# Projection, first block: where the squares of x are written, and the order of square, normed x and remainders

## The chip, the cores and the metric

The kernel runs on one core of one Trainium2 chip. The metric is the device time of one launch in microseconds (us). Before the change it is 2312.03 us, the median of 3 runs (2311.45 to 2313.1).

## The reference, cut to what matters

Two groups of tokens, 1024 latent tokens and 256 context tokens, pass through two layers that share their weights. The part of a layer that matters here is its front:

```python
def rms_norm(x, g):
    xf = x.astype(jnp.float32)
    y = xf * lax.rsqrt(jnp.mean(xf * xf, axis=-1, keepdims=True) + EPS)
    return (y * g.astype(jnp.float32)).astype(x.dtype)
...
    h = rms_norm(x, g_pre) * (1.0 + scale[:, None, :]) + shift[:, None, :]
    z = h @ w_in
```

x has 1280 rows of 1024 values. z has 3104 columns, which are split into the queries, keys and values of an attention with 8 heads (A), of a differential attention (B) and of a gated linear attention (C), and into a gate path. Columns of A are normed by head, and columns of A and B of the latent tokens get a rotary embedding. After the three mixers a gated output projection adds its normed result to x. Everything is float32.

## The kernel before, in words

A hardware loop runs over the two layers. Each layer is a row of blocks: modulation (scale and shift out of a condition vector), projection, gated linear attention, attention, output. What is changed lies in the projection.

**Tiles and numbers.** The 1280 rows are 10 tiles of 128 rows (0 to 9; T is 10). In float32 each product would be slow, so both factors are split into a rounded high part and a remainder (h_hi and h_lo, w_hi and w_lo, in a packed float32 format), and three products are summed: h_hi by w_hi, h_hi by w_lo, h_lo by w_hi. Both h_hi and h_lo hold all 10 tiles, as 8 chunks of 128 by 1280 columns. The columns of w_in come in 7 blocks. The first block has 512 columns, 1024 to 1535 (B's keys and values), and is worked out tile by tile while h itself is made. So in block 0 a use is a tile, and iteration j of the loops below is the same on all engines.

**One tile of h takes these steps.** SP loads x into one of two buffers (`load_x`, L87). ACT squares it, sums the squares along the row in the same instruction and takes the root (`square`, L109). DVE takes the reciprocal and multiplies x by it, into x_normed, of which there is one buffer (`norm_x`, L119). PE transposes it in 8 pieces (`turn`, L126). DVE applies scale and shift to the 8 pieces, out of PSUM into h32, of which there is one buffer (`affine`, L508). ACT rounds h32 into h_hi (`hi_h`, L427). DVE subtracts, h32 minus h_hi, into h_lo (`lo_h`, L518). PE multiplies, 24 matmuls of 512 columns (`product`, L390). ACT copies the sum out of PSUM (`evacuate`, L438). DVE copies half of it and applies the rotary embedding to the other half (for the latent tiles 0 to 7), in 5 instructions (`finish_tile`, L553). SP stores the result to z_scratch (`store_z`, L342).

Before the change the squares themselves, which nobody reads, are written into x_normed. So `square(t)` waits until PE has transposed tile t-1 out of it (semaphore p_turned).

**The order is written out by hand**, and each engine works through its own list strictly in order. In iteration j of block 0 the lists are:

- PE: product of tile j, then turn of tile j+2.
- ACT: evacuate(j), hi_h(j+2), square(j+3). In iteration 0 the high parts of weights 8 to 11 follow.
- DVE: affine(j+2), lo_h(j+2), norm_x(j+3), finish_tile(j-1).
- SP: load_x(j+4), then store_z(j). Loading x for tile t waits until norm_x(t-2) has freed its buffer, and the store waits for finish_tile(j). So the load of x for tile 5 (iteration 1) is in SP's list behind the store of tile 0, that for tile 6 behind the store of tile 1, and so on. Those for tiles 3 and 4 have no store ahead of them.

Ahead of these loops ACT does: high parts of weights 0 to 3, hi_h(0), weight 4, hi_h(1), square(2), weights 5 to 7 (L473 to L480). DVE does: affine(0), lo_h(0), affine(1), lo_h(1), norm_x(2) (L592 to L596). POOL makes all remainders of weights (w_lo, L501) in order, each when its w_hi is there. PE waits for w_lo chunk by chunk in the first product.

Tiles 0 and 1 are squared and normed in the modulation block, by the same helpers (L238, L245, L263 and L279).

Of the kernel before, what the change touches and what calls it, by code (L numbers as in the profile page):

```python
# [21 lines left out]
ACT = mybir.ActivationFunctionType  # L22
# [16 lines left out]
KD = D_MODEL // P  # L39
TS = DEC_SEQ // P  # L40
TP = SEQ // P
T = TS + TP
# [16 lines left out]
def tile_rows(t):  # L59

    return slice(t * P, (t + 1) * P)
# [14 lines left out]
class ProjectionFront:  # L76
# [29 lines left out]
                         self.io["w_in"][bass.ds(self.l, 1), k * P:(k + 1) * P, c0:c0 + cols].rearrange("a p n -> (a p) n")  # L106
                         ).then_inc(s[f"p_w{n % STAGES}"], 16)

    def square(self, act, t):  # L109
        s, ss = self.s, self.ss  # L110
        act.wait_ge(s[f"p_x{t % 2}"], 16 * (t // 2 + 1))
        if t:
            act.wait_ge(s["p_turned"], t)
        act.activation(self.xn[:, :], self.xs[:, t % 2, :], ACT.Square, accum_out=ss[:, 0, t:t + 1]).then_inc(s["p_sq"], 1)
        act.wait_ge(s["p_sq"], t + 1)
        act.activation(ss[:, 1, t:t + 1], ss[:, 0, t:t + 1], ACT.Sqrt, bias=self.per["eps"][:, :],
                       scale=1.0 / D_MODEL).then_inc(s["p_std"], 1)

    def norm_x(self, dve, t):  # L119
        s, ss = self.s, self.ss  # L120
        dve.wait_ge(s["p_std"], t + 1)
        dve.reciprocal(ss[:, 2, t:t + 1], ss[:, 1, t:t + 1]).then_inc(s["p_rstd"], 1)
        dve.wait_ge(s["p_rstd"], t + 1)
        dve.tensor_scalar(self.xn[:, :], self.xs[:, t % 2, :], ss[:, 2, t:t + 1], None, ALU.mult).then_inc(s["p_xn"], 1)

    def turn(self, pe, t):  # L126
# [158 lines left out]
def projection_block(nc, l, io, per, f, s):  # L285

    with ExitStack() as ctx:  # L287
# [4 lines left out]
        h_lo = sb("h_lo", [P, KD, TOK], F32R)  # L292
# [47 lines left out]
        @block.sync  # L340
        def _(sp):
            def store_z(b, t):  # L342
                i = b * T + t
                sp.wait_ge(s["p_zo"], i + 1)
                c0 = BLOCKS[b][1]
                sp.dma_start(Zs[tile_rows(t), c0:c0 + NB], zo[:, i % 3, :]).then_inc(s[f"p_out{i % 3}"], 16)
                if t >= TS:
                    rows = slice((t - TS) * P, (t - TS + 1) * P)
                    outs = {0: (), NB: (("new_a_k", 0, A_KV), ("new_a_v", A_KV * HEAD_DIM, A_KV)),
                            2 * NB: (("new_b_k", 0, B_HEADS), ("new_b_v", B_HEADS * B_V, B_HEADS))}[c0]  # L350
                    for name, c, heads in outs:
                        dst = io[name][bass.ds(l, 1), :, rows, :].rearrange("a h t d -> t (a h) d")
                        sp.dma_start(dst, zo[:, i % 3, c:c + heads * HEAD_DIM].rearrange("t (h d) -> t h d", h=heads)
                                     ).then_inc(s[f"p_new{i % 3}"], 16)

            def store_u(i):
                b, what, j = uses[i]
                q = Z_BLOCKS * T + i - U_USE0
                tb = tok_block(j)
                sp.wait_ge(s["p_ev"], i + 1)  # L360
                r0 = BLOCKS[b][1] - U_COL0 + int(what[1]) * P
                sp.dma_start(Us[r0:r0 + P, tb], zo[:, q % 3, 0:tb.stop - tb.start]).then_inc(s[f"p_out{q % 3}"], 16)

            f.load_x(sp, 2)
            f.load_w(sp, STAGES, KD)
            f.load_x(sp, 3)
            for b, (kind, _, _) in enumerate(BLOCKS):
                for t in range(T):  # L370
                    if b == 0 and t + 4 < T:
                        f.load_x(sp, t + 4)
                    if t == 0:
                        f.load_w(sp, (b + 1) * KD, (b + 1) * KD + (KD if b else STAGES))
                    elif b == 0 and t == T - 4:
                        f.load_w(sp, KD + STAGES, 2 * KD)
                    if kind == "z":
                        store_z(b, t)
                if kind == "u":
                    for i in range(first_use[b], last_use[b] + 1):  # L380
                        store_u(i)

            n = Z_BLOCKS * T + len([u for u in uses if u[1][0] == "u"])
            for i in range(3):
                sp.wait_ge(s[f"p_out{i}"], 16 * len(range(i, n, 3)))
                sp.wait_ge(s[f"p_new{i}"], 16 * new_stores(i, Z_BLOCKS * T))
# [37 lines left out]

        @block.scalar
        def _(act):
            def hi_h(t):  # L427
                act.wait_ge(s["p_h32"], t + 1)
                act.copy(h_hi[:, :, tile_rows(t)], h32[:, :, :]).then_inc(s["p_hhi"], 1)

            def hi_w(n):
                cols = BLOCKS[n // KD][2]
                act.wait_ge(s[f"p_w{n % STAGES}"], 16 * (n // STAGES + 1))
                if n >= RING:
                    free_ring(act, n)
                act.copy(w_hi[:, n % RING, 0:cols], stage[:, n % STAGES, 0:cols]).then_inc(s["p_whi"], 1)  # L436

            def evacuate(i):  # L438
                b, what, j = uses[i]
                act.wait_ge(s["p_acc"], i + 1)  # L440
                acc = zp[i % 4]
                if what == "z":
                    if i >= 3:
                        act.wait_ge(s["p_zo"], i - 2)
                    if BLOCKS[b][1] <= NB:
                        w = (A_HEADS if BLOCKS[b][1] == 0 else A_KV) * HEAD_DIM
                        if i > T:
                            act.wait_ge(s["p_hss"], i - T)
                        act.activation(tm[:, 0, 0:w], acc[:, 0:w], ACT.Square)
                    act.copy(zt[:, i % 3, :], acc[:, :]).then_inc(s["p_ev"], 1)  # L450
                elif what[0] == "u":
                    q = Z_BLOCKS * T + i - U_USE0
                    n = tok_block(j).stop - tok_block(j).start
                    act.wait_ge(s[f"p_out{q % 3}"], 16 * len(range(q % 3, q, 3)))
                    act.activation(zo[:, q % 3, 0:n], acc[:, 0:n], ACT.Silu).then_inc(s["p_ev"], 1)
                elif what == "cv":
                    act.copy(per["cv"][:, j, :], acc[:, 0:2 * P]).then_inc(s["p_ev"], 1)
                else:
                    tb = tok_block(j)
                    rows = 2 * RANK if what == "lr" else P  # L460
                    dst = per["lrT"] if what == "lr" else per["cqT"] if what == "cT0" else per["ckT"]
                    act.copy(dst[0:rows, tb], acc[0:rows, 0:tb.stop - tb.start]).then_inc(s["p_ev"], 1)

            def head_std(i):
                if BLOCKS[i // T][1] > NB:
                    return
                heads = A_HEADS if BLOCKS[i // T][1] == 0 else A_KV
                n = i - T + 1
                act.wait_ge(s["p_hss"], n)
                act.activation(hst[:, i % 2, 1, 0:heads], hst[:, i % 2, 0, 0:heads], ACT.Sqrt, bias=per["eps"][:, :],  # L470
                               scale=1.0 / HEAD_DIM).then_inc(s["p_hstd"], 1)

            for n in range(STAGES):  # L473
                hi_w(n)
            hi_h(0)
            hi_w(4)
            hi_h(1)
            f.square(act, 2)
            for n in range(5, KD):
                hi_w(n)  # L480
            for i, (b, what, j) in enumerate(uses):
                if i == last_use[b] and b + 1 < len(BLOCKS):
                    for k in range(4, KD):
                        hi_w((b + 1) * KD + k)
                evacuate(i)
                if 0 < i <= Z_BLOCKS * T:
                    head_std(i - 1)
                if b == 0 and j + 2 < T:
                    hi_h(j + 2)
                    if j + 3 < T:  # L490
                        f.square(act, j + 3)
                if i == first_use[b] and b + 1 < len(BLOCKS):
                    for k in range(4):
                        hi_w((b + 1) * KD + k)
# [10 lines left out]
        def _(dve):  # L505
# [86 lines left out]
            affine(0)  # L592
            lo_h(0)
            affine(1)
            lo_h(1)
            f.norm_x(dve, 2)  # L596
            for i, (b, what, j) in enumerate(uses):
                if b == 0 and j + 2 < T:
                    affine(j + 2)
                    lo_h(j + 2)  # L600
                    if j + 3 < T:
                        f.norm_x(dve, j + 3)
                if i < Z_BLOCKS * T:
                    head_sums(i)
                if 0 < i <= Z_BLOCKS * T:
                    finish_tile(i - 1)
# [1315 lines left out]
```

## Time and profile before

| what | us |
|---|---|
| time, median of 3 runs (lowest, highest) | 2312.03 (2311.45, 2313.1) |
| the profiled execution's own time | 2315.04 |
| its span, first to last instruction | 2313.2 |
| PE busy (share) | 2099.9 (91%) |
| DVE busy | 1409.4 (61%) |
| ACT busy | 854.5 (37%) |
| POOL busy | 958.6 (41%) |
| mean granted clock of TensorE | 0.959 of full |

Block 0 of the projection runs from 64.66 us to about 144 us of the span in the first layer, and from 1218.28 us to about 1299 us in the second. PE is TensorE, DVE VectorE, ACT ScalarE, POOL GpSimd and SP SyncE, whose list issues the DMAs here. A row of a timeline has the start, the duration, the engine, the line and operation, what is written and read, the count, and in brackets how long the engine was idle ahead of it and who ended that. The recorded durations of matmuls overlap: their ends are modelled.

### The profile page before, as it was taken

The numbers are of one execution on the slowest core, as the hardware profiler recorded it, in microseconds if no ns is written. First come the engines' busy times: TensorE is split into PE (matmuls) and PEld (weight loads), VectorE is DVE, ScalarE is ACT, GpSimd is POOL, SyncE is SP. The second block draws the span as 40 slices with busy tenths as digits, with TensorE's granted clock in tenths as the row PEclk, the third lists the DMA queues.
The fourth block names the chain that finished last, engine by engine and source line by source line (L and its number), as shares of the span: only waits on it lengthen the run. The fifth ranks groups of instructions, "written<-read, shape, count | busy, mean of one in ns | idle before, by whom it ended". The sixth has DMA issues, their size and how long they took to land. (4 is left out here: it accounts for less than half of the span.)

```text
span 2313.2 us, 28623 instructions
## 1 busy us (share of the span) xinstructions
PE 2099.9 (91%) x10525; PEld 1474.2 (64%) x10525; DVE 1409.4 (61%) x2322; ACT 854.5 (37%) x1760; POOL 958.6 (41%) x512
## 2 busy tenths in 40 slices
PE   3799999898999999979837999998989999999798
PEld 1578898665555555537716788986655555555386
DVE  1668300296788788876516673003967887888774
ACT  1432221333555555442124322214335555554421
POOL 0211111243888888840002111112438888887400
PEclk9999999798999999999969999998989999999899
DMA  7342221201111110024363322212011111100243
GB/s 276 105 123 87 73 64 58 49 2 43 20 20 26 27 20 19 14 88 131 108 263 109 117 91 69 64 60 48 2 43 20 20 26 27 20 19 14 101 120 107
DMA packets 188757, 155.74 MB, mean 67 GB/s; under 512 B 125181, under 2 KB 150209, under 8 KB 186561
## 3 DMA queue, kind: packets, MB, share of 16 engines
q1 hardware_dynamic: 185424, 153.35, 22.0%
q8 instruction: 86, 1.41, 0.3%
q10 hardware_dynamic: 3184, 0.47, 0.1%
q14 instruction: 63, 0.51, 0.1%
HBM read 115.37 MB, written 38.42 MB: 66 GB/s over the span
## 5 line engine op out<-in xcount | busy, mean ns | idle before, releaser
L1159 POOL TENSOR_TENSOR prob_sums<-prob_sums,probs 128x1024 f32<-128x1024 f32 x246 | 586.8, 2385 | 72.7 <-ACT probs L1324 44.5
L1324 ACT ACTIVATE probs<-scores 128x512 f32<-128x512 f32 x672 | 360.8, 603 | 374.5 <-PE scores L1219 159.0
L501 POOL TENSOR_TENSOR w_lo<-w_stage,w_hi 128x512 fp32r<-128x512 f32 (+1 forms) x112 | 134.5, 1232 | 824.2 <-ACT w_hi L436 824.2
L1390 DVE TENSOR_REDUCE neg_max_parts<-work 128x1 f32<-128x512 f32 (+1 forms) x640 | 396.1, 684 | 68.2 <-PE work L1197 62.8
L403 PE MATMUL z_acc<-w_hi,h_hi 128*128 128x512 f32 (+1 forms) x640 | 237.7, 371 | 11.7 <-DVE h_lo L520 8.9
L403 PE MATMUL z_acc<-w_lo,h_hi 128*128 128x512 f32 (+1 forms) x640 | 234.9, 367 | 0.0
L403 PE MATMUL z_acc<-w_hi,h_lo 128*128 128x512 f32 (+1 forms) x640 | 234.7, 367 | 0.0
L825 DVE MEMSET k_stackB<- 128x24 f32 (+1 forms) x4 | 0.9, 218 | 346.6 <-PEq L287 346.6
L403 PE MATMUL z_acc<-h_hi,w_lo 128*128 128x512 f32 (+1 forms) x528 | 187.0, 354 | 0.0
L403 PE MATMUL z_acc<-h_hi,w_hi 128*128 128x512 f32 (+1 forms) x528 | 186.9, 354 | 0.0
L403 PE MATMUL z_acc<-h_lo,w_hi 128*128 128x512 f32 (+1 forms) x528 | 186.7, 354 | 0.0
L1422 DVE RECIPROCAL recip_sums<-work 128x512 f32<-128x512 f32 x32 | 107.4, 3358 | 79.8 <-PE work L1250 79.8
L1233 PE MATMUL att_out<-probs,vB 128*64 128x512 f32 x640 | 154.3, 602 | 0.6 <-DVE oa L1401 0.6
L1233 PE MATMUL att_out<-probs,vA 128*64 128x512 f32 x640 | 154.2, 603 | 0.0
L1156 POOL TENSOR_TENSOR prob_sums<-probs 128x1024 f32<-128x1024 f32 x32 | 76.5, 2390 | 181.2 <-ACT probs L1324 181.2
L1216 PE MATMUL scores<-qTA,kTA 128*128 128x512 f32 (+1 forms) x352 | 143.1, 409 | 2.8 <-ACT probs L1324 1.7
L403 PEld LDWEIGHTS z_acc<-w_hi,h_hi 128*128 128x128 f32 x640 | 122.6, 192 | 33.8 <-DVE h_lo L520 9.9
L1217 PE MATMUL scores<-qT2A,kTA 128*128 128x512 f32 (+1 forms) x352 | 135.8, 388 | 0.0
L403 PEld LDWEIGHTS z_acc<-w_hi,h_lo 128*128 128x128 f32 x640 | 122.5, 191 | 19.9
L403 PEld LDWEIGHTS z_acc<-w_lo,h_hi 128*128 128x128 f32 x640 | 122.6, 192 | 18.4
L1197 PE MATMUL work<-kTA,qTA 128*128 128x512 f32 (+1 forms) x416 | 126.0, 398 | 7.8 <-DVE qTA L1376 3.9
L1219 PE MATMUL scores<-qT2B,kTB 128*128 128x512 f32 (+1 forms) x352 | 121.1, 417 | 8.0 <-ACT probs L1324 8.0
(244 smaller groups left out, 3781.6 us busy)
## 6 DMA issues: line engine op xcount, KB each, us to landing
w_stage<-in_w_in SPq DMA_DIRECT2D x96, 256.0 KB, 3.0
mod_w<-in_w_mod SPq DMA_DIRECT2D x16, 1024.0 KB, 14.2
z_scratch<-z_out SPq DMA_DIRECT2D x60, 256.0 KB, 2.0
cv<-u_scratch SPq DMA_DIRECT2D x20, 512.0 KB, 6.3
mod_w<-in_w_mod SPq DMA_DIRECT2D x16, 512.0 KB, 21.1
u_scratch<-z_out SPq DMA_DIRECT2D x32, 256.0 KB, 2.0
out_y_sample<-y_tiles SPq DMA_DIRECT2D x16, 512.0 KB, 5.1
q_rawA<-z_scratch SPq DMA_DIRECT2D x16, 320.0 KB, 4.0
```

The lines of the kernel that those rows point to most:

```text
L403: mm = pe.matmul(acc, w_ap if w_first else h_ap, h_ap if w_first else w_ap, start=(k == 0 and q == 0), stop=(k == KD - 1 and q == 2))
L501: pool.tensor_tensor(w_lo[:, n % RING, 0:cols], stage[:, n % STAGES, 0:cols], w_hi[:, n % RING, 0:cols].bitcast(F32), ALU.subtract).then_i ...
L1156: ins = pool.tensor_tensor(a, pr[:, (n - 1) % NPB, :], pr[:, n % NPB, :], ALU.add)
L1159: ins = pool.tensor_tensor(a, a, pr[:, n % NPB, :], ALU.add)
L1197: mm = pe.matmul(bank[:, x * SEQ:x * SEQ + n], qT[u][0:rows, tile_rows(t)], kT[u][0:rows, k0:k0 + n], start=True, stop=True)
L1216: pe.matmul(out, kT[u][:, keys], qT[u][:, q], start=True, stop=False)
L1217: mm = pe.matmul(out, kT2[:, keys], qT2[u][:, q], start=False, stop=True)
L1219: mm = pe.matmul(out, kT[u][:, keys], qT2[u][:, q], start=True, stop=True)
L1233: mm = pe.matmul(ob[rows, :], v[u][:, j, :], probs[:, q], start=(j == 0), stop=(j == KT_S - 1))
L1324: act.activation(pr[:, n % NPB, c * NB:(c + 1) * NB], sc[m % SCORE_BANKS][:, :], ACT.Exp, scale=SCALE[u]).then_inc(s["a_exp"], 1)
L1390: dve.tensor_reduce(dst, src, AX_X, ALU.max, negate=True).then_inc(s["a_wkdve"], 1)
L1422: dve.reciprocal(rs[:, :], wk[sums_use(p) % WORK_BANKS][:, :]).then_inc(s["a_wkdve"], 1)
```

## The change

Three things are changed in block 0, and the same in both layers.

- The squares of tiles 2 to 9 are written to the columns of h_lo that belong to tile 9 (`scratch`), which are free until lo_h(9). Their wait on p_turned is gone from ACT and stands in `norm_x` on DVE instead, ahead of the instruction that writes x_normed. Tiles 0 and 1 still use x_normed.
- On ACT square(j+3) stands ahead of hi_h(j+2), and square(2) ahead of hi_h(1).
- On DVE norm_x(j+3) stands ahead of lo_h(j+2), and norm_x(2) ahead of lo_h(1).

SP's, PE's and POOL's lists are not touched.

```diff
--- before.py
+++ after.py
@@ -106,12 +106,14 @@
                          self.io["w_in"][bass.ds(self.l, 1), k * P:(k + 1) * P, c0:c0 + cols].rearrange("a p n -> (a p) n")
                          ).then_inc(s[f"p_w{n % STAGES}"], 16)
 
-    def square(self, act, t):
+    def square(self, act, t, scratch=None):
         s, ss = self.s, self.ss
         act.wait_ge(s[f"p_x{t % 2}"], 16 * (t // 2 + 1))
-        if t:
-            act.wait_ge(s["p_turned"], t)
-        act.activation(self.xn[:, :], self.xs[:, t % 2, :], ACT.Square, accum_out=ss[:, 0, t:t + 1]).then_inc(s["p_sq"], 1)
+        if scratch is None:
+            scratch = self.xn[:, :].rearrange("p (k c) -> p k c", k=KD)
+            if t:
+                act.wait_ge(s["p_turned"], t)
+        act.activation(scratch, self.xs[:, t % 2, :].rearrange("p (k c) -> p k c", k=KD), ACT.Square, accum_out=ss[:, 0, t:t + 1]).then_inc(s["p_sq"], 1)
         act.wait_ge(s["p_sq"], t + 1)
         act.activation(ss[:, 1, t:t + 1], ss[:, 0, t:t + 1], ACT.Sqrt, bias=self.per["eps"][:, :],
                        scale=1.0 / D_MODEL).then_inc(s["p_std"], 1)
@@ -121,6 +123,8 @@
         dve.wait_ge(s["p_std"], t + 1)
         dve.reciprocal(ss[:, 2, t:t + 1], ss[:, 1, t:t + 1]).then_inc(s["p_rstd"], 1)
         dve.wait_ge(s["p_rstd"], t + 1)
+        if t:
+            dve.wait_ge(s["p_turned"], t)
         dve.tensor_scalar(self.xn[:, :], self.xs[:, t % 2, :], ss[:, 2, t:t + 1], None, ALU.mult).then_inc(s["p_xn"], 1)
 
     def turn(self, pe, t):
@@ -424,6 +428,8 @@
 
         @block.scalar
         def _(act):
+            scratch = h_lo[:, :, tile_rows(T - 1)]
+
             def hi_h(t):
                 act.wait_ge(s["p_h32"], t + 1)
                 act.copy(h_hi[:, :, tile_rows(t)], h32[:, :, :]).then_inc(s["p_hhi"], 1)
@@ -474,8 +480,8 @@
                 hi_w(n)
             hi_h(0)
             hi_w(4)
+            f.square(act, 2, scratch)
             hi_h(1)
-            f.square(act, 2)
             for n in range(5, KD):
                 hi_w(n)
             for i, (b, what, j) in enumerate(uses):
@@ -486,9 +492,9 @@
                 if 0 < i <= Z_BLOCKS * T:
                     head_std(i - 1)
                 if b == 0 and j + 2 < T:
+                    if j + 3 < T:
+                        f.square(act, j + 3, scratch)
                     hi_h(j + 2)
-                    if j + 3 < T:
-                        f.square(act, j + 3)
                 if i == first_use[b] and b + 1 < len(BLOCKS):
                     for k in range(4):
                         hi_w((b + 1) * KD + k)
@@ -592,14 +598,14 @@
             affine(0)
             lo_h(0)
             affine(1)
+            f.norm_x(dve, 2)
             lo_h(1)
-            f.norm_x(dve, 2)
             for i, (b, what, j) in enumerate(uses):
                 if b == 0 and j + 2 < T:
                     affine(j + 2)
-                    lo_h(j + 2)
                     if j + 3 < T:
                         f.norm_x(dve, j + 3)
+                    lo_h(j + 2)
                 if i < Z_BLOCKS * T:
                     head_sums(i)
                 if 0 < i <= Z_BLOCKS * T:
```

## Rows read from the trace of the kernel before

**Rows 1.** PE's waits over the whole span: who waited for whom, total us, times, longest.

```profile
PE h_tr L132 <- DVE x_normed L124: 21.1, 14, 2.0
...
PE z_acc L403 <- DVE h_lo L520: 8.9, 2, 4.5
...
PE z_acc L403 <- POOL w_lo L501: 2.7, 6, 0.8
```

**Rows 2.** Timeline of ACT in block 0, layer 1: tiles 4 and 5, and the last square.

```profile
94.09 1.05 ACT L429 CAST h_hi<-h 128x1024 fp32r<-128x1024 f32 x1 [4.40 <-DVE h L514]
95.59 1.06 ACT L114 ACTIVATE x_normed<-x_tiles 128x1024 f32<-128x1024 f32 x1 [0.45 <-DMA x_tiles<-in_x_sample]
...
96.97 0.57 ACT L450 COPY z_raw<-z_acc 128x512 f32<-128x512 f32 x1
...
129.18 1.06 ACT L114 ACTIVATE x_normed<-x_tiles 128x1024 f32<-128x1024 f32 x1 [0.54 <-DMA x_tiles<-in_x_prompt]
```

**Rows 3.** Timeline of DVE at the same place: remainders, finish_tile, next affine.

```profile
95.17 1.22 DVE L520 TENSOR_TENSOR h_lo<-h,h_hi 128x1024 fp32r<-128x1024 f32 x1 [1.12 <-ACT h_hi L429]
...
97.96 0.28 DVE L585 COPY z_out<-z_raw 128x256 f32<-128x256 f32 x1
...
99.74 2.64 DVE L514 TENSOR_SCALAR h<-h_tr,h_scale,h_shift 128x128 f32<-128x128 f32 x8
```

**Rows 4.** Timeline of SP's queue at the same place.

```profile
100.31 0.34 SPq L94 DMA_DIRECT2D x_tiles<-in_x_sample  x1
```

**Rows 5.** The tile x_tiles, 90 to 135 us: its DMAs' time to landing.

```profile
DMA to landing us min/median/max: 3.5/3.6/3.8
```

**Rows 6.** Timeline of DVE at the end of block 0, layer 1.

```profile
133.34 2.64 DVE L514 TENSOR_SCALAR h<-h_tr,h_scale,h_shift 128x128 f32<-128x128 f32 x8
137.10 1.23 DVE L520 TENSOR_TENSOR h_lo<-h,h_hi 128x1024 fp32r<-128x1024 f32 x1 [1.11 <-ACT h_hi L429]
138.24 0.28 DVE L585 COPY z_out<-z_raw 128x256 f32<-128x256 f32 x1
```

**Rows 7.** Timeline of PE: the first matmul of tile 9, layer 1.

```profile
138.38 0.50 PE L403 MATMUL z_acc<-w_hi,h_hi 128*128 128x512 f32 x1
```

**Rows 8.** Timeline of ACT at the start of block 0, layer 1.

```profile
68.35 1.05 ACT L114 ACTIVATE x_normed<-x_tiles 128x1024 f32<-128x1024 f32 x1
...
69.73 1.64 ACT L436 CAST w_hi<-w_stage 128x512 fp32r<-128x512 f32 x3
```

**Rows 9.** Timeline of PE: transposes of tiles 2 and 3, layer 1.

```profile
75.27 1.04 PE L132 MATMUL h_tr<-ident,x_normed 128*128 128x128 f32 x8
...
82.49 1.09 PE L132 MATMUL h_tr<-ident,x_normed 128*128 128x128 f32 x8 [0.70 <-DVE x_normed L124]
```

**Rows 10.** Timeline of DVE, layer 1: affine of tiles 2 and 3, the first finish_tile.

```profile
76.34 2.65 DVE L514 TENSOR_SCALAR h<-h_tr,h_scale,h_shift 128x128 f32<-128x128 f32 x8 [5.53 <-PE h_tr L132]
...
83.62 2.65 DVE L514 TENSOR_SCALAR h<-h_tr,h_scale,h_shift 128x128 f32<-128x128 f32 x8 [1.19 <-PE h_tr L132]
...
89.64 0.29 DVE L585 COPY z_out<-z_raw 128x256 f32<-128x256 f32 x1
```

**Rows 11.** Timelines of DVE and POOL, layer 1: instructions that overlap.

```profile
62.88 1.72 DVE L520 TENSOR_TENSOR h_lo<-h,h_hi 128x1024 fp32r<-128x1024 f32 x1 [1.11 <-ACT h_hi L429]
...
63.48 2.25 POOL L501 TENSOR_TENSOR w_lo<-w_stage,w_hi 128x512 fp32r<-128x512 f32 x1
...
70.41 1.53 POOL L501 TENSOR_TENSOR w_lo<-w_stage,w_hi 128x512 fp32r<-128x512 f32 x1 [3.43 <-ACT w_hi L436]
...
73.14 1.27 POOL L501 TENSOR_TENSOR w_lo<-w_stage,w_hi 128x512 fp32r<-128x512 f32 x1
```

**Rows 12.** Timelines of ACT and PE, layer 2: last square, last transposes, tile 9.

```profile
1282.94 1.06 ACT L114 ACTIVATE x_normed<-x_tiles 128x1024 f32<-128x1024 f32 x1 [0.73 <-DMA x_tiles<-out_y_prompt]
...
1285.46 1.56 PE L132 MATMUL h_tr<-ident,x_normed 128*128 128x128 f32 x8 [2.03 <-DVE x_normed L124]
...
1293.50 0.39 PE L403 MATMUL z_acc<-w_hi,h_hi 128*128 128x512 f32 x1
```

## The prediction

> **What bounds the kernel now.** The first view is that of PE's waits [rows 1]. PE is busy for nine tenths of the span, so its idle time is the place to look. In block 0 it waits 14 times for the normed x (21.1 us, the longest 2.0), twice for the first h_lo, and 6 times for a w_lo. After those it has no wait for a z_acc at all: from the last tile of block 0 on, the projection is PE-bound, and whatever moves the first matmul of tile 9 moves the rest of the layer.
>
> The second view asks what makes the normed x late, in the timelines of the steady part. ACT squares tile 5 at 95.59 after an idle piece that a DMA ended, not DVE and not PE [rows 2]: x had only just landed. All five squares of tiles 5 to 9 in the layer end such an idle piece (the first and the last stand in the rows), and they are (129.18 - 95.59) / 4 = 8.40 us apart. The loop around them is closed through SP. Finish_tile starts at 97.96, which is 2.37 after the square, behind norm_x in DVE's list [rows 2, 3]. SP stores that tile and then issues the next x at 100.31, 2.35 later [rows 4]. It lands 3.5 to 3.8 us after [rows 5], and the next square starts: 2.37 + 2.35 + 3.63 = 8.35, against 8.40 seen. So the pace of tiles 5 to 9 is set by square, norm_x, finish_tile, store, load. Rounding to h_hi and the remainder are not in this loop: they run at 94.09 and 95.17 while the load flies [rows 2, 3]. Only tiles 3 and 4, whose loads have no store ahead of them in SP's list, go at another pace: there the chain affine, hi_h, square, norm_x, turn decides.
>
> **The change part by part.** *Steady part (tiles 5 to 9).* Taking p_turned off ACT frees nothing: it had long been reached when x landed. What counts is the order. The square waits for x, and hi_h(j+2) is now queued behind it on ACT; lo_h(j+2) waits for hi_h; finish_tile(j-1), which SP's store and through it the next load wait for, is behind lo_h on DVE. Let S be the start of a square. ACT is free for its next instruction at S + 1.38 (96.97 - 95.59) [rows 2]; there hi_h starts, as affine is done by then (it starts 5.38 after the square before and takes 2.65 of the 9.6). Lo_h follows 1.08 after hi_h (95.17 - 94.09), so at S + 2.46; norm_x lies in that gap, its next instruction being possible at S + 2.37. Finish_tile follows lo_h by 1.14 (138.24 - 137.10) [rows 6], at S + 3.60 in place of S + 2.37. The loop becomes 3.60 + 2.35 + 3.68 = 9.63, which is 1.23 us longer per tile, and there are 4 such steps: +4.92 us a layer.
>
> *End of the block.* Affine(9) follows finish_tile by 1.78 (99.74 - 97.96) [rows 3]: at S9 + 5.38 in place of 4.16. Lo_h(9) is 3.76 later (137.10 - 133.34) [rows 6] and tile 9's first matmul 1.28 after that (138.38 - 137.10) [rows 7]: S9 + 10.42 in place of S9 + 9.20, +1.22 a layer. In between PE has slack: product of tile 8 starts at S9 + 3.74 (2.46 + 1.28) and takes 5.5 (6.36 between unhindered transposes, below, less 0.85 for these).
>
> *Start, first piece.* Square(2) now runs while ACT waited for affine(1), and the weights 5 to 7 are rounded in its old place: 69.73 - 68.35 = 1.38 earlier [rows 8]. PE stands on w_lo here, so up to 1.38 is gained. But lo_h(1), from 68.48 to 69.71, now lies where POOL wants to begin (69.03). The trace shows such meetings [rows 11]: a w_lo that met h_lo took 2.25 us, one that met norm_x 1.53, where an undisturbed one takes 1.27, and that h_lo took 1.72 where others take 1.23 [rows 6]. Each time the later one waits for the earlier one's end. W_lo(5) then ends at 69.7 + 1.24 = 70.9; before, disturbed by norm_x, it ended at 71.94. I take 1.03 gained; the ends are 0.7 and 1.38.
>
> *Start, second piece.* The transposes of tiles 2 and 3 were 82.49 - 75.27 = 7.22 apart, with an idle of 0.70 shown and some 0.16 more hidden in the modelled end of the matmul [rows 9]. Square(3) and norm_x(3) are now ready well before PE is, so 0.86 goes and 6.36 is left; affine(3) loses in addition the 0.06 of the wake-up: 0.92 gained.
>
> *Start, third piece.* From affine(3) to the first finish_tile it took 89.64 - 83.62 = 6.02 [rows 10]. Now it is 2.68 (3.76 - 1.08, to hi_h) + 1.08 + 1.14 = 4.90, if nothing is in the way. But POOL's four remainders 8 to 11 (earlier now, from about 80.3 to 85.3, kept back at their start by lo_h(2)) meet norm_x(4), due at 84.44. It waits until about 85.24, lo_h(3) goes at 85.9 in place of 85.4, and 5.37 remain: 0.65 gained. Without the meeting it would be 1.12.
>
> The first load in the loop, x of tile 5, is thus issued 1.03 + 0.92 + 0.65 = 2.60 earlier; the bounds are 1.9 and 3.42.
>
> The Trainium skill (SBUF — State Buffer, "Who interferes with whom") says that a VectorE instruction with two SBUF inputs, or in a 2-port mode, and a GpSimd one that reads SBUF shut each other out for a whole instruction. The trace agrees (2.25 beside 1.27). If they did not, the gain at the start would be 3.42 a layer and the sum 1.6 us smaller in all.
>
> *Sum of a layer.* -2.60 + 4.92 + 1.22 = +3.54 us.
>
> *Layer 2.* Here the execution shown lost time before: after an idle of 2.03 the transposes of tile 9 ran at half clock (1.56 us in place of 1.09), as did the start of tile 8's product, and tile 9's first matmul came at 1293.50, 10.56 after the last square, in place of 9.20 [rows 12]. With the change tile 9 waits for h_lo until 10.42 anyway, which covers that loss: +3.54 - 1.22 = +2.3. The sum over both layers is 3.5 + 2.3 = 5.9 us against this execution (2315.04, so 2320.9), and up to 7.1 against one in which the clock did not fall. I take 6.2. The median shown lies 3.0 below the profiled execution; a difference carries over: 2312.03 + 6.2 = 2318.2 us.
>
> *Costed at nothing.* The squares go in 8 chunks of 128 values into a packed format; hi_h writes the same form and takes 1.05, as the square does [rows 2]. Bounds: 0 to 0.05 a tile. The wait on p_turned in norm_x is met, since affine of that tile has waited for it just before. If it were late, lo_h and finish_tile would be queued behind it; it can't be. PE writes and reads nothing of tile 9's columns of h_lo before lo_h(9).
>
> **The rivals.**
> *Cover holds, faster.* If the load of x were not what closes the loop (x there when evacuate ends), a tile would be bounded by DVE: 4.90 + 1.78 = 6.68 us, under the 8.40 seen. Four steps at -1.72, with -2.6 at the start and nothing at the end, make -9.5 a layer, 2293 us. It decides from the point at which x lands before ACT's evacuation of the tile. For it: PE's waits name norm_x, which comes earlier in the list. Against it: every square from tile 5 on ended a wait for its DMA, and the load is issued behind a store of the tile that DVE finishes last. Chance 0.08.
> *Nearly balanced.* The mechanism is mine, but the start brings all of 3.42 a layer, or the load takes 0.2 less when it is issued at other moments (3.5 at least [rows 5], four times a layer): +3.7 to +4.5, about 2316.2, within the noise. Chance 0.24.
> *Clock.* PE's idle piece per tile grows from 2.0 to about 2.8 us, and after one of 2.03 the clock did fall. A fall that lasts as long as the one seen costs about 1.5 us, which fits the slack of every tile. It costs if it lasts: at half clock a product takes twice 5.5, with 1.56 for transposes 12.5 against 9.63, and 5 tiles in 2 layers give +29, some 2347 us. For: idle time in every tile. Against: PE is busy for 6.5 us behind each idle piece, and the one fall seen cost 1.36 and not 5.5, so the clock was back within the product [rows 12]. Chance 0.04.
> *Nothing happens.* ACT's or DVE's new order is hidden altogether, because finish_tile is not what SP waits for: 2312. Against it stands the SP row, 2.35 behind finish_tile's start. Chance 0.04.
>
> **How the numbers follow.** My forecast, slower by 5 to 7.5, has 0.60. Its range with the unknown terms (start 1.9 to 3.42, loads 3.5 to 3.8, clock at the end of each layer) is 2315.8 to 2320.5. For 8 in 10 I take 2314 to 2321.5, which takes in the balanced case and leaves out the faster one and the throttled one. A change of 0.2% (4.6 us) is about what can be told from none. Slower by more: 0.66 (forecast, clock, the edge of the balanced case). Within: 0.25. Faster: 0.09.
>
> **What would show it.** Squares of tiles 5 to 9 about 9.6 us apart in place of 8.4; each directly followed by hi_h on ACT; finish_tile 3.6 after the square; PE idle ahead of transposes from tile 5 on near 2.8, and before that, at tiles 3 and 4, gone; a new wait of PE for h_lo at tile 9, about 1.2; x of tile 5 issued near 89.4 in place of 92.0 (89.64 + 2.35); first matmul of tile 9 near 141.9 in layer 1. It would be wrong if squares from tile 5 on ended no wait for a DMA, if their distance stayed at 8.4 or fell, or if a later block took the shift back.

## The result, and the profile after

The changed kernel takes 2320.92 us (median of 6 runs, 2319.63 to 2323.83), the kernel before beside it 2313.19 (6 runs, 2311.45 to 2315.61). The ratio is 1.0035, 95% interval 1.0022 to 1.0048: slower by 7.7 us, at least 5. The forecast was 2318.2 us, +6.2 on the 2312.03 known then. The profiled executions are nearer to each other, 2320.19 against 2315.04 us, spans 2318.2 and 2313.2.

The first view is again that of PE's waits, over the whole span:

```profile
PE h_tr L136 <- DVE x_normed L128: 19.7, 10, 2.7
PE z_acc L407 <- DVE h_lo L526: 10.8, 4, 4.5
...
PE z_acc L407 <- POOL w_lo L507: 2.2, 5, 1.1
```

Against [rows 1] the waits for the normed x are 10 in place of 14: those for tiles 3 and 4 are gone. The ten for tiles 5 to 9 have hardly grown, from 1.83 us each (18.3 in all; the 1.5 that 21.1 / 14 gives has the short ones in it) to 1.97. There are two new waits for h_lo, at tile 9 of each layer.

Each tile is longer by 1.2 us all the same, and this view shows little of it, for two reasons. First, PE's product now waits a little for the h_lo of its own tile, and the view does not count that. Here are the transposes of tile 5 in layer 1 and the first matmul of the product behind them, that of tile 4, after the change and then before it:

```profile
94.58 1.09 PE L136 MATMUL h_tr<-ident,x_normed 128*128 128x128 f32 x8 [1.72 <-DVE x_normed L128]
95.79 0.50 PE L407 MATMUL z_acc<-w_hi,h_hi 128*128 128x512 f32 x1
```

```profile
98.10 1.09 PE L132 MATMUL h_tr<-ident,x_normed 128*128 128x128 f32 x8 [1.75 <-DVE x_normed L124]
98.95 0.47 PE L403 MATMUL z_acc<-w_hi,h_hi 128*128 128x512 f32 x1
```

That is 1.21 in place of 0.85, and lo_h(4), which starts at 94.51 (below), ends at 95.74. Second, in some tiles TensorE's clock fell to half, and slower matmuls filled what would have been idle time. Here are PE's row for the transposes of tile 6 and the view by windows of the stretch from there to 106.90, whose third-last number is the granted clock:

```profile
104.15 1.97 PE L136 MATMUL h_tr<-ident,x_normed 128*128 128x128 f32 x8 [2.58 <-DVE x_normed L128]
```

```profile
104.20:106.90 2.70, 2.70 (x11) 2.51 (x12) 2.56 (x6) 0.32 (x1) 0.00 (x0) 0.50 0.00 0
```

The timeline of ACT in the steady part of layer 1, for [rows 2]:

```profile
92.07 1.06 ACT L116 ACTIVATE h_lo<-x_tiles 128x1024 fp32r<-128x1024 f32 x1 [4.94 <-DMA x_tiles<-in_x_sample]
...
93.45 1.03 ACT L435 CAST h_hi<-h 128x1024 fp32r<-128x1024 f32 x1
...
101.63 1.06 ACT L116 ACTIVATE h_lo<-x_tiles 128x1024 fp32r<-128x1024 f32 x1 [6.67 <-DMA x_tiles<-in_x_sample]
...
130.54 1.06 ACT L116 ACTIVATE h_lo<-x_tiles 128x1024 fp32r<-128x1024 f32 x1 [6.86 <-DMA x_tiles<-in_x_prompt]
```

A square now ends an idle piece of 5 to 7 us, not of 0.5, as hi_h is queued behind it. Hi_h starts 1.38 us after the square. The five squares are (130.54 - 92.07) / 4 = 9.62 us apart, where they were 8.40. The timeline of DVE at the same place, for [rows 3]:

```profile
93.78 0.75 DVE L128 TENSOR_SCALAR x_normed<-x_tiles,x_stats 128x1024 f32<-128x1024 f32 x1
94.51 1.23 DVE L526 TENSOR_TENSOR h_lo<-h,h_hi 128x1024 fp32r<-128x1024 f32 x1
95.66 0.29 DVE L591 COPY z_out<-z_raw 128x256 f32<-128x256 f32 x1
```

Finish_tile starts at 95.66, which is 3.59 after the square and was 2.37. The queue of SP follows it, for [rows 4]. The two rows are the loads of x for tiles 5 and 6, and that of tile 6 is issued 2.34 after the start of finish_tile.

```profile
88.56 0.34 SPq L94 DMA_DIRECT2D x_tiles<-in_x_sample  x1
...
98.00 0.34 SPq L94 DMA_DIRECT2D x_tiles<-in_x_sample  x1
```

The time from issue to landing has not moved [rows 5]; this is the view of the tile x_tiles from 85 to 136 us:

```profile
DMA to landing us min/median/max: 3.5/3.6/3.8
```

The start of block 0, in the timelines of PE, POOL and DVE, for [rows 9 to 11]. The last row of PE is tile 9's first matmul, for [rows 7]:

```profile
73.62 1.03 PE L136 MATMUL h_tr<-ident,x_normed 128*128 128x128 f32 x8
79.98 1.03 PE L136 MATMUL h_tr<-ident,x_normed 128*128 128x128 f32 x8
...
141.05 0.50 PE L407 MATMUL z_acc<-w_hi,h_hi 128*128 128x512 f32 x1 [1.01 <-DVE h_lo L526]
```

```profile
68.48 1.81 POOL L507 TENSOR_TENSOR w_lo<-w_stage,w_hi 128x512 fp32r<-128x512 f32 x1 [2.06 <-ACT w_hi L442]
```

```profile
81.06 2.65 DVE L520 TENSOR_SCALAR h<-h_tr,h_scale,h_shift 128x128 f32<-128x128 f32 x8 [1.38 <-PE h_tr L136]
83.62 0.16 DVE L124 RECIPROCAL x_stats<-x_stats 128x1 f32<-128x1 f32 x1
83.81 1.33 DVE L128 TENSOR_SCALAR x_normed<-x_tiles,x_stats 128x1024 f32<-128x1024 f32 x1
85.07 1.21 DVE L526 TENSOR_TENSOR h_lo<-h,h_hi 128x1024 fp32r<-128x1024 f32 x1
86.20 0.28 DVE L591 COPY z_out<-z_raw 128x256 f32<-128x256 f32 x1
```

The transposes are 6.36 apart without a wait. Both meetings of POOL and DVE are there: w_lo(5) took 1.81 us in place of an undisturbed 1.27, and norm_x(4) 1.33 in place of 0.75.

A small table takes block 0 and what follows by layer, from the starts of instructions of PE (us). The end of the projection is the start of the first instruction behind it. Block 0 is counted from its first matmul, at 64.66 and 1218.28 before, at 64.10 and 1220.21 after:

| | before, layer 1, 2 | after, layer 1, 2 |
|---|---|---|
| to tile 9's first matmul | 73.72, 75.22 | 76.95, 77.08 |
| to the end of the projection | 369.33, 370.68 | 372.58, 372.71 |

So block 0 grew by 3.2 us in layer 1 and 1.9 in layer 2, and the rest of the projection handed it on whole (3.25 and 2.03). Together that is 5.1 to 5.3 us, about the 5.0 us between the two spans. What lies outside the two projections differs too, by -0.6 ahead of the first, -0.8 between them and +1.0 behind the second, and nearly cancels.

### The profile page after: what moved, and what is told of

Read it like the earlier page. It is cut to its first block and busy times, and to the rows that moved or that the text cites. A ratio compares the mean times of both kernels' runs of the same rounds, so it can differ in the third digit from the quotient of the medians.

```text
span 2318.2 us, 28625 instructions
## 1 busy us (share of the span) xinstructions
PE 2104.4 (91%) x10525; PEld 1476.5 (64%) x10525; DVE 1410.8 (61%) x2322; ACT 853.1 (37%) x1760; POOL 959.6 (41%) x512
```

## The experiments

Each kernel ran on the same chip as the kernel before, beside it, and is told as its distance from that. Line numbers are those of the kernel in question. Where a diff shows one place of several, its first line says so.

**The place of the squares alone.** All orders are put back to those of before; the scratch columns and the moved wait stay.

```diff
 # against the changed kernel; the same in all four places of the order
+hi_h(j + 2)
 f.square(act, j + 3, scratch)
-hi_h(j + 2)
...
+lo_h(j + 2)
 f.norm_x(dve, j + 3)
-lo_h(j + 2)
```

> The squares go to tile 9's columns of h_lo and p_turned is waited for on DVE, but every order is that of before. My theory (the order decides, the place of the squares does not): no change, 0 +- 1 us against the kernel before, squares of tiles 5 to 9 still 8.4 us apart. Rival (writing to those columns, or the wait moved to DVE, costs time itself): slower by 1 us or more, up to all of the 7.7 us of the change; a square instruction clearly over 1.06 us, or DVE idle ahead of norm_x.

Measured: 2313.36 against 2312.31 us, ratio 1.0005 (0.9996 to 1.0015). No difference that can be told; the interval leaves room for 3.5 us at most. The square takes 1.06 us as before, and the squares are (128.63 - 95.22) / 4 = 8.35 apart. So the new place, the chunked write into the packed format and the moved wait cost block 0 nothing that its trace shows (tile 9's first matmul comes 73.68 after the block's first, before 73.72); what cost is the order.

**ACT's order alone.**

```diff
 # DVE, against the changed kernel; norm_x(2) goes behind lo_h(1) in the same way
+lo_h(j + 2)
 f.norm_x(dve, j + 3)
-lo_h(j + 2)
```

> Only ACT's order is changed (square ahead of hi_h); on DVE lo_h stays ahead of norm_x. My theory (a loop square, norm_x, finish_tile, store, load of x, in which all that DVE must do ahead of finish_tile counts): after a square at S, hi_h at S + 1.38, lo_h at S + 2.46, reciprocal and norm_x behind it, finish_tile at S + 4.46 in place of 2.37; squares 10.5 us apart, +2.1 a step, 4 steps and the end of the block, less 2.2 at the start: +8.3 a layer, +16.5 us in all, clearly slower than the full change. Rival (only hi_h behind the waiting square counts, DVE's order does not): as the full change, +7.7 us, 9.6 apart.

Measured: 2333.14, ratio 1.0094 (1.0078 to 1.0109), +20.8 us. The rival's +7.7 is ruled out, and mine was 4 us too small. The loop itself is as told: ACT's squares are 10.42 apart, and after the one at 95.35 DVE's timeline has

```profile
97.79 1.23 DVE L526 TENSOR_TENSOR h_lo<-h,h_hi 128x1024 fp32r<-128x1024 f32 x1 [4.02 <-ACT h_hi L435]
99.13 0.75 DVE L128 TENSOR_SCALAR x_normed<-x_tiles,x_stats 128x1024 f32<-128x1024 f32 x1
99.80 0.29 DVE L591 COPY z_out<-z_raw 128x256 f32<-128x256 f32 x1
```

with finish_tile 4.45 after the square. What I missed is at the start. There lo_h and norm_x follow each other on DVE while POOL makes its remainders, and they take turns, once at tile 2 and once more at tile 3. From DVE's and then POOL's timeline:

```profile
69.86 1.56 DVE L128 TENSOR_SCALAR x_normed<-x_tiles,x_stats 128x1024 f32<-128x1024 f32 x1
...
80.82 1.58 DVE L128 TENSOR_SCALAR x_normed<-x_tiles,x_stats 128x1024 f32<-128x1024 f32 x1
```

```profile
69.10 1.78 POOL L507 TENSOR_TENSOR w_lo<-w_stage,w_hi 128x512 fp32r<-128x512 f32 x1 [2.05 <-ACT w_hi L442]
70.84 1.72 POOL L507 TENSOR_TENSOR w_lo<-w_stage,w_hi 128x512 fp32r<-128x512 f32 x1
...
80.05 1.80 POOL L507 TENSOR_TENSOR w_lo<-w_stage,w_hi 128x512 fp32r<-128x512 f32 x1 [6.26 <-ACT w_hi L442]
```

The second meeting costs more than the first, since PE stands on that normed x. This is PE's row for the transposes of tile 3:

```profile
82.46 1.09 PE L136 MATMUL h_tr<-ident,x_normed 128*128 128x128 f32 x8 [1.31 <-DVE x_normed L128]
```

Counted from the block's first matmul, the transposes of tile 2 come at 9.93 and those of tile 3 at 17.74. Before they came at 10.61 and 17.83, with the full change at 9.52 and 15.88. The load of tile 5 came at 26.99 (before: 27.34), a gain of 0.35 where I had 2.2.

**DVE's order alone.**

```diff
 # ACT, against the changed kernel; square(2) goes behind hi_h(1) in the same way
+hi_h(j + 2)
 f.square(act, j + 3, scratch)
-hi_h(j + 2)
```

> Only DVE's order is changed (norm_x ahead of lo_h); on ACT hi_h stays ahead of square. My theory: hi_h is done while the load flies, but lo_h is queued behind norm_x and stands ahead of finish_tile: finish_tile at S + 3.51 in place of 2.37, squares 9.5 us apart, and 1.14 us more at each of six places of a layer with nothing gained at the start: +6.8 a layer, +13.7 us in all. Rival (what costs is hi_h queued behind the square on ACT): as the kernel before, 0 us, or faster.

Measured: 2332.25, ratio 1.0080 (1.0067 to 1.0094), +19.9 us. The rival's 0 is ruled out: with hi_h out of the square's way on ACT the kernel is slower than with the full change. ACT's timeline shows the pace I had told, (137.37 - 99.67) / 4 = 9.43, and squares that wait 0.3 to 0.6 us for their DMA as before the change:

```profile
99.67 1.06 ACT L116 ACTIVATE h_lo<-x_tiles 128x1024 fp32r<-128x1024 f32 x1 [0.60 <-DMA x_tiles<-in_x_sample]
...
137.37 1.06 ACT L116 ACTIVATE h_lo<-x_tiles 128x1024 fp32r<-128x1024 f32 x1 [0.40 <-DMA x_tiles<-in_x_prompt]
```

The start was again sized too well. In DVE's timeline lo_h(1) and lo_h(2) waited for POOL, and in POOL's a w_lo waited for lo_h(1):

```profile
70.46 2.29 DVE L526 TENSOR_TENSOR h_lo<-h,h_hi 128x1024 fp32r<-128x1024 f32 x1
...
84.02 2.30 DVE L526 TENSOR_TENSOR h_lo<-h,h_hi 128x1024 fp32r<-128x1024 f32 x1
```

```profile
71.64 2.24 POOL L507 TENSOR_TENSOR w_lo<-w_stage,w_hi 128x512 fp32r<-128x512 f32 x1
```

PE waited longer for that w_lo, and behind the wait its clock was at half (granted 0.50 from 73.9 to 76.6):

```profile
73.93 0.80 PE L407 MATMUL z_acc<-w_hi,h_hi 128*128 128x512 f32 x1 [1.24 <-POOL w_lo L507]
...
76.66 1.33 PE L136 MATMUL h_tr<-ident,x_normed 128*128 128x128 f32 x8
```

So the transposes of tile 2 come 1.64 later than before, of which about 0.9 is the late w_lo and about 0.7 the half clock. The latter is an estimate: the last w_lo ended at 75.11, and from such a start it took PE 0.80 to the transposes in the kernel before (74.47 to 75.27). Tile 5's load is 4.2 later than before where I had 1.1 (31.53 after the first matmul), and that with four steps of 1.03 and 1.24 at the end is nearly all of the 9.7 us that tile 9's first matmul is late in layer 1 (83.40 after the block's first, in place of 73.72).

**The start alone.** The new orders for tiles 2 to 4, the old ones from tile 5 on.

```diff
 # ACT; DVE with norm_x and lo_h in the same way
-if j + 3 < T:
+if j + 3 < 5:
     f.square(act, j + 3, scratch)
 hi_h(j + 2)
+if 5 <= j + 3 < T:
+    f.square(act, j + 3, scratch)
```

> The new orders for tiles 2, 3 and 4 alone, whose x is loaded before SP's first store; from tile 5 on the old orders. My theory: the gain at the start stays, 2.6 to 2.9 us a layer, and the loop keeps its 8.4 us a tile: -5.5 us in all (-5 to -7). Rival (the early squares gain nothing, since the pace from tile 5 on is set by something that does not start earlier): 0 us. Rival (the loss of the change sits at the start): slower.

Measured: 2306.59, ratio 0.9974 (0.9965 to 0.9984), -5.7 us. Tile 9's first matmul comes 71.17 after the block's first, 2.55 earlier than before, and the squares from tile 5 on are (126.63 - 92.98) / 4 = 8.41 apart. So the gain at the start can be had without the loss in the loop, and has the size told (2.55 a layer).

**Finish_tile ahead of the remainder.**

```diff
 affine(j + 2)
 if j + 3 < T:
     f.norm_x(dve, j + 3)
+if i:
+    finish_tile(i - 1)
 lo_h(j + 2)
...
-if 0 < i <= Z_BLOCKS * T:
+if 0 < i <= Z_BLOCKS * T and not early:
     finish_tile(i - 1)
```

> The full change, and DVE's finish_tile(j-1) moved ahead of lo_h(j+2) in block 0; SP's list as before. My theory (the change is slower because hi_h and lo_h stand ahead of finish_tile, which the store and the next load of x wait for): finish_tile is back at 2.4 us after the square, squares of tiles 5 to 9 are 8.4 us apart again, the start gains 3 to 4 us a layer, the end of the block loses 1.1: -2.7 a layer, -5.3 us in all (-3 to -8), x of tile 5 issued at about 87. Rival (hi_h queued behind a square that waits for its load is what costs): still slower than before, by 4 us or more, since ACT's order is that of the change.

Measured: 2309.40 against 2312.94, ratio 0.9988 (0.9979 to 0.9997), -3.5 us. ACT's order is that of the change, a square still waits 3.5 to 5.2 us for its DMA with hi_h behind it, and yet the loss is gone:

```profile
91.78 1.06 ACT L116 ACTIVATE h_lo<-x_tiles 128x1024 fp32r<-128x1024 f32 x1 [4.07 <-DMA x_tiles<-in_x_sample]
...
125.14 1.06 ACT L116 ACTIVATE h_lo<-x_tiles 128x1024 fp32r<-128x1024 f32 x1 [4.67 <-DMA x_tiles<-in_x_prompt]
```

That is 8.34 a tile. A hi_h behind a waiting square costs only through what stands behind lo_h. The gain is 1.8 us under what I gave: up to tile 9 it is 1.9 us in layer 1, not 2.7. The start is as told: the square of tile 5 comes 27.02 after the block's first matmul in place of 30.93, 3.9 earlier. The end of the block is not: from the last square to tile 9's first matmul (125.14 to 136.59) it is 11.45 in place of 9.20, a loss of 2.25 where I had 1.1. PE now waits for the later h_lo, at tile 8 for 1.63 and at tile 9 for 0.29. In both layers its view of waits counts 16 for h_lo, 26.3 us, of which the two ahead of the first products (4.46 and 3.83) are not new.

**Loads of x one iteration earlier,** under the changed kernel and under the kernel before.

```diff
 # SP, block 0; load_x(4) ahead of t = 0's weights
-if b == 0 and t + 4 < T:
-    f.load_x(sp, t + 4)
...
+if b == 0 and t + 5 < T:
+    f.load_x(sp, t + 5)
 if kind == "z":
     store_z(b, t)
```

> The full change, and SP issues each load of x one iteration earlier, ahead of the store (load_x(t+5) ahead of store_z(t)). My theory (the load closes the loop, and the new order is good once it does not): no square waits for its DMA, a tile is bounded by DVE at 6.7 us in place of 9.6, -11 us a layer, about 2291 us, -22 against before. Rival (the new order costs in itself): 2313 or more, whatever the loads do.

> The kernel before with the same earlier loads of x. My theory: squares no longer wait for x, the chain affine, hi_h, lo_h, norm_x, finish_tile on DVE sets 7.8 us a tile in place of 8.4, 5 steps a layer: -2.9 a layer, about -6 us. With the run of the change with early loads beside it, this gives what the new order is worth without the loop: about 16 us. Rival (the load does not close the loop before either, it lands just in time): 0 us.

Measured: 2292.78, ratio 0.9918 (0.9904 to 0.9931), -20.2 us, under the change; 2304.39, ratio 0.9965 (0.9951 to 0.9978), -8.6 us, under the kernel before. No square waits for a DMA in either. ACT's timeline and then DVE's of the changed kernel with early loads:

```profile
94.42 1.06 ACT L116 ACTIVATE h_lo<-x_tiles 128x1024 fp32r<-128x1024 f32 x1
```

```profile
95.75 2.64 DVE L522 TENSOR_SCALAR h<-h_tr,h_scale,h_shift 128x128 f32<-128x128 f32 x8
...
102.42 2.64 DVE L522 TENSOR_SCALAR h<-h_tr,h_scale,h_shift 128x128 f32<-128x128 f32 x8
```

One affine is 6.67 after the other (told: 6.68), and PE does not wait for a normed x any more. Under the kernel before the squares are 7.77 apart (94.54 and 102.31; told: 7.8). So the same order that costs 7.7 us behind the loop of loads is worth 11.6 us once the loop is open. I had given 16 for that difference: the two sides missed by about 2 and 3 us, and whether that is scatter the runs don't tell (each told value lies within the interval of its ratio).

**Both together.**

> The full change, finish_tile ahead of lo_h, and the earlier loads of x together. My theory: DVE has 2.6 + 0.9 + 1.8 + 1.1 = 6.4 us of work a tile with no wait left in it, which is PE's own pace of 6.36: 0.3 us a tile less than with early loads alone, 2288 to 2291 us. Rival: PE or another wait comes in between and the order of finish_tile makes no difference to early loads alone.

Measured: 2293.03, ratio 0.9917 (0.9903 to 0.9930), the same as early loads alone; the rival holds. Tile 9's first matmul comes 62.85 after the block's first, against 62.39 with early loads alone: affines are 6.6 apart, hardly less, and PE waits for h_lo at tile 3 (0.78 us), which the earlier order avoids.

**Remainders of weights out of norm_x's way.**

```diff
 # ACT
+if b == 0 and j == 2:
+    for k in range(4):
+        hi_w(KD + k)
 if b == 0 and j + 2 < T:
...
-if i == first_use[b] and b + 1 < len(BLOCKS):
+if b and i == first_use[b] and b + 1 < len(BLOCKS):
```

> The full change, but ACT rounds weights 8 to 11 in iteration 2, ahead of square(5), in place of iteration 0, so that POOL's remainders run where DVE has no instruction with such operands. My theory (norm_x(4) met a w_lo and waited for its end): norm_x(4) takes 0.75 us in place of 1.33, lo_h(3) comes 3.4 to 3.8 us after affine(3) in place of 4.0, x of tile 5 is issued some 0.25 us earlier against affine(3); the time moves by 0.5 us at most, which can't be told. Rival (that norm_x was long for another reason, its place right behind affine or the square beside it): still about 1.3 us.

Measured: 2321.38 us, from a single run, which can't be told from the full change. DVE's timeline has

```profile
81.33 2.65 DVE L523 TENSOR_SCALAR h<-h_tr,h_scale,h_shift 128x128 f32<-128x128 f32 x8 [1.35 <-PE h_tr L136]
84.08 0.75 DVE L128 TENSOR_SCALAR x_normed<-x_tiles,x_stats 128x1024 f32<-128x1024 f32 x1
85.10 1.22 DVE L529 TENSOR_TENSOR h_lo<-h,h_hi 128x1024 fp32r<-128x1024 f32 x1 [0.26 <-ACT h_hi L435]
```

Norm_x(4) is back at 0.75 us and lo_h(3) at 3.77 behind affine(3), where it was 4.01. SP issues x of tile 5 at 88.61, 7.28 after affine(3), where it was 7.50. The long norm_x came from POOL's work beside it: POOL's remainders 8 to 11 now start at 87.97.

**The changed kernel once more.**

> The changed kernel itself, once more beside the kernel before, since block 0 of its profile accounts for 5.1 us and the medians are 7.7 apart. If only block 0 is longer (5.1, or 6.4 against executions of before without the fall of the clock at tile 9), the ratio lies at 1.0022 to 1.0028. Rival (something behind block 0 costs 1 to 3 us more): 1.0033 or above again, and the profile shows the projection's end or later blocks behind by more than block 0.

Measured: 2319.86 against 2311.93, ratio 1.0031 (1.0022 to 1.0041), +7.2 us by the ratio. The projection from its first matmul to its end took 372.30 and 373.21 us in its profile. The interval, 1.0022 to 1.0041, holds both answers (1.0022 to 1.0028, and 1.0033 or above), so this run does not decide between them.

## Why the prediction was right

**The loop.** The mechanism was right, step by step: ACT free at S + 1.38 (told 1.38), finish_tile at S + 3.59 (told 3.60), load issued 2.34 later (2.35), squares 9.62 apart (9.63). That the loop runs through DVE's finish_tile and SP's store, and is not one of ACT's queue, is shown by finish_first (same ACT order, 8.34 a tile); that the load closes it, by the two runs with early loads. One sign was told too simply: PE's idle piece ahead of the transposes, near 2.8 from tile 5 on. It was 2.5 to 2.7 in the tiles whose last product ran at full clock (2.58 and 2.53 in layer 1), and 1.1 to 1.7 where it ran in part at half clock; at tile 5 itself it was 1.72 and 1.95.

**The end of the block.** From the last square at 130.54 to tile 9's first matmul at 141.05 it is 10.51 (told 10.42), with PE's new wait for h_lo of 1.01 (told 1.2).

**The start.** Tile 5's load was issued 24.46 after the block's first matmul in place of 27.34: 2.88 gained, told 2.60. The first piece brought 1.09 (transposes of tile 2: 73.62 - 64.10 in place of 75.27 - 64.66; told 1.03), the second 0.91 (told 0.92), the third 0.88 in place of 0.65. The third was sized a little low: I let norm_x(4) wait 0.80 (84.44 to 85.24), and it lost 0.58 (1.33 in place of 0.75). The lower bound that the prediction gives for the start, 1.9, does not follow from its own pieces (0.70 + 0.92 + 0.65 = 2.27); the measured 2.88 lies above both.

The Trainium skill (SBUF — State Buffer, "Who interferes with whom") has a VectorE instruction with two SBUF inputs, or in a 2-port mode, and a GpSimd one that reads SBUF shut each other out for a whole instruction. The trace agrees, with 1.33 for 0.75 and 1.81 for 1.27, and the run with the remainders moved took the first of them away.

**The layers.** +3.2 in layer 1 (told +3.5). The measured terms add up to it: -2.88 at the start, -0.08 from the first load's landing, +4.88 in the four steps, +1.31 at the end of the block. +1.9 in layer 2 (told +2.3), where the loss at half clock that the profile of before had is now hidden behind the wait for h_lo. The told 2.3 sets the end of that block to nothing; by the prediction's own times it is 10.42 against 10.56, which makes 2.2.

**The clock.** It fell in some tiles, as told, and cost nothing of the path. In layer 1 PE had been idle for 2.58 us ahead of the transposes of tile 6; these took 1.97 us at 104.15, and the granted clock was 0.50 (1.2 of 2.4 GHz) up to 106.9 and 1.00 from 107.3 on. Yet the squares there are 9.56 and 9.65 apart.

**What the total hides.** The median, 2320.92, lies within the 8-in-10 range (2314 to 2321.5), but just above the narrower range (2315.8 to 2320.5), and +7.7 just above the 5 to 7.5 of the forecast. The sum for block 0 was 5.9 to 7.1 us; the pair of profiles gives 5.1, the two pairs of medians 7.7 and 7.9 (7.2 by the second ratio). So the total came out near the forecast with a part that the forecast does not explain. Four layers of kernels with the old pace (before, and the place of the squares alone) average 369.8 us for the projection, four of the change (both its profiles) 372.7: 5.7 us for two layers. Whether the other 1.5 to 2 us of the medians are the scatter of a few runs or lie in a later stage stays open: between block 0 of layer 1 and that of layer 2 lie 1153.6 us in the profile of before, 1156.1 after and 1157.3 in the second profile of the change, 1150.9 with the squares' place alone. The change's 3.2 of block 0 are in these, and two kernels of the old pace differ by 2.7 there, as much as is sought.

**Where the sums failed** is in the two experiments with one engine's order alone, mainly by the same term. I had carried the exclusion of POOL and DVE as one collision of known place. With other orders at the start they met two or three times in a row, and each meeting put off the next. In the run with DVE's order alone the half clock at the start, about 0.7 us a layer, comes on top. In the run with finish_tile ahead it is the end of the block that was sized too low.

## What to carry to other kernels

Before an instruction is moved ahead of a wait, find what closes the loop: here the load of the next tile stood behind a store, and whatever put off that store's producer lengthened each tile by nearly as much (finish_tile 1.22, 1.14 and 2.08 us later, tiles 1.22, 1.03 and 2.02 longer), however idle the engines. A half of such a reorder can be far worse than the whole (+20.8 and +19.9 against +7.7), and the same reorder is worth 11.6 us once the load is issued earlier. So move the load first, then reorder: the changed kernel with early loads, 2292.8 us, is the fastest here (with finish_tile moved as well it is no different). Without touching the loads the start alone has the lowest median, 2306.6, and its interval overlaps that of finish_tile ahead of the remainder.

## What was not expected of the hardware

DVE and POOL can fall into taking turns. With DVE's order alone both had instructions in a row that read two SBUF operands: lo_h took 2.29 us in place of 1.23 and w_lo 2.24 in place of 1.27 in the same few us, so that each went at little more than half its pace. With ACT's order alone norm_x took its turn in the same way, 1.56 and 1.58 in place of 0.75 beside w_lo of 1.72 to 1.80. That each waited for the other's instruction is read from these durations.
